# Delta-rule stage: the first pair's projection joins the stream of dense pieces, and the pairs' feature products sit one step later

## The chip, the cores and the metric

The kernel runs on one core of one Trainium2 chip. The metric is the time of one execution on the device in microseconds (us); less is better. A kernel is launched as one program for the five engines: TensorE (PE in the profile), VectorE (DVE), ScalarE (ACT), GpSimd (POOL) and SyncE (SP, which issues the loads of the weights). Each engine works through its own list of instructions in order, and the lists meet only at semaphores.

## What is computed

Two small language-model blocks, one after the other, on 512 tokens of width 1024. The change touches only the first layer's second mixer, an RWKV-7 group with 8 heads of 64:

```python
proj = xn @ ab_w_in[j]
y_a = gla_group(proj[..., :GLA_COLS], ...)
y_b = rwkv7_group(proj[..., GLA_COLS:], ...)      # r, w, k, v, a, g: 3*512 + 64 + 64 + 128 columns
h = h + concatenate([y_a, y_b]) @ w_mix_out[layer]
```

In that group each of the projected streams is mixed with its own value one token earlier (`mu`), and from r, k, v, the decay w and the rate a the delta rule is run over the tokens, in chunks of 64; its outcome is normalised by head, gated and multiplied by `w_mix_out`.

## The kernel before

The stage `rwkv` works in feature-major tiles of 128 features by 512 tokens. Two heads fill 128 partitions, so there are four pairs of heads, p = 0 to 3. All dense matmuls are made of three products (high by high, low by high, high by low halves of weights and activations): one block of 128 output features is 8 k-tiles by 3, so 24 matmuls of 128x512, or for the memory's keys and values of 128x256.

For each pair there are three generators, one next after another: features (6 steps: the tokens' shift, sigmoids, norm, decay, transposes), heads (11 steps: grams, the inverse of a triangle by squarings, applications) and tail (11 steps: the states' chain, normalisation, gate). `streams` interleaves three generators on every engine, in this order in each step: `chain(0)` (pairs 0, then 2), `chain(1)` (pairs 1, then 3, entered 14 steps later) and `dense()`. A step stands at the same place in the lists of TensorE, VectorE and ScalarE, so what an engine does in step n for pair 1 lies behind what it does in step n for pair 0, and behind both lies that step's dense part.

`dense()` spreads work that no chain waits for: the projections of pairs 1, 2 and 3 (`project`, three blocks each), the first add of outputs (`first`, out0: eight blocks of 3 matmuls) and the keys and values of the memory for the next layer (`blocks`, sixteen of 24 matmuls of 256 columns). With `fine=True` `fm_tensor` yields after every second k-tile, so that one piece is 6 matmuls, and four pieces are a block. The pieces before lie at steps 3 to 14 (pair 1), 17 to 28 (pair 2), 31 to 42 (pair 3), 43 to 50 (out0) and 52 to 67 (memory); steps 1, 2, 15, 16, 29, 30 and 51 have none. The projection of pair 0 is made whole ahead of `streams`.

PSUM has eight banks, handed out in rotation: chains use banks 0 to 4 (`of`), the dense stream bank 7 alone (`of_dense`), so each dense block waits until the result of the one before has been read out of bank 7. For a projection this is ScalarE's copy into one of the three tiles `raws` in `project_scalar`; for out0 it is VectorE's add onto `hT`.

Weights come through three raw slots (`wraw`), are rounded by ScalarE into `whi` (`W.round`) and have their rest made by VectorE into `wlo` (`W.rest`), two units ahead. A unit is 256 columns, or 128 for the last of a pair. `W.ready` waits for the rest.

In the features, TensorE makes w and a (`w`, `a`), the norm of k (`kk`), the transposes of v (`vT`), the bonus (`bonus`) and the transposes `adT`, `beT`, `keT`. Between them the other engines work in turn, each in order; on VectorE the second of the six steps has five instructions with the scan of the decay, the third has four with the shifts of r and v.

Of the kernel before, what the change touches and what calls it, by code (L numbers as in the profile page):

```python
# [1 line left out]

# [6 lines left out]
ALU = mybir.AluOpType  # L9
# [390 lines left out]
def build(nc, D, phases):  # L400
    ctx = ExitStack()
    with ctx:
# [112 lines left out]
        def fm_tensor(pe, S, units, src, made, N=T, of=range(8), fresh=None, fine=False, sum_at=2):  # L515


            for i, (name, parts, bn, blocks) in enumerate(units):
                u = W.take(name, parts, bn)
                early = fresh if i == 0 else None  # L520
                for group in [blocks] if fresh and i < 2 else [[b] for b in blocks]:
                    bs = [ps.take(*key, of=of) for key, _, _ in group]
                    for k in range(u.kts):
                        if early and k == sum_at:
                            early.sum(pe, of)
                        for (key, m0, m), b in zip(group, bs):
                            pe.wait_ge(early.raw(k) if early else made(k))
                            if k == 0:
                                pe.wait_ge(W.ready(name), ps.empty(*key))
                            i_ = mm3(pe, b[0:m, 0:N], u, k, m0, m0 + m, src[k], k == 0, k == u.kts - 1)  # L530
                            if k == u.kts - 1:
                                i_.then_inc(*up(S.P, *key, unit=name if key == blocks[-1][0] else None))
                                if early:
                                    S.P.mark("norm", "read", k)
                        if early and k < u.kts - 1:
                            i_.then_inc(*up(S.P, "norm", "read", k))
                        if fine and k % 2 and k < u.kts - 1:
                            yield
                    for _ in group:
                        yield  # L540
# [1385 lines left out]
        def rwkv(ends, nxt, l_kept):  # L1926
# [13 lines left out]
            for n in ("c16", "c16t", "coff", "c64s", "c64i", "cid", "bones"):  # L1940
# [6 lines left out]
                    for c in range(2)]  # L1947
# [3 lines left out]
            rest_mu = sml[:, 32:44]  # L1951
            u_lr = fm_units("lr", 256, [(Wi[:, 2064:2128], 0), (Wi[:, 3152:3216], 64), (Wi[:, 3216:3344], P)])
            u_p = [fm_units(f"rkv{p}", 384, [(Wi[:, o + P * p:o + P * p + P], P * n)
                                             for n, o in enumerate((1552, 2128, 2640))]) for p in range(4)]
            out0 = add_units("out0", [P], Wo[512:640, :])

            out = [(("out", "unit", b0), [(Wo[640:1024, b0:b0 + 512], 0)], 512, [(("out", b0 // P + m), m) for m in range(4)])
# [6 lines left out]
            ready = lambda k: NEVER  # L1964
            DECAY = -0.6065306597126334
            STEPS_F, STEPS_H, STEPS_T = 6, 11, 11
            HALVES = (slice(0, 64), slice(64, P))

            def chunk(c):
# [10 lines left out]
            def streams(q, features, heads, tail, project, first, blocks, last):  # L1980

                def chain(c):
                    if c:
                        yield from steps(14, iter(()))
                    for p in (c, c + 2):
                        yield from steps(STEPS_F, features(q, p))
                        yield from steps(STEPS_H, heads(q, p))
                        yield from steps(STEPS_T, tail(q, p))

                def dense():  # L1990
                    yield from steps(2, iter(()))
                    yield from steps(14, project(q, 1))
                    yield from steps(14, project(q, 2))
                    yield from steps(12, project(q, 3))
                    yield from steps(9, first(q))
                    yield from steps(16, blocks(q))
                    yield from last(q)

                together(chain(0), chain(1), dense())
# [9 lines left out]
            def tensor(pe):  # L2009
                pe.wait_ge(*ends())  # L2010
                for _ in fm_tensor(pe, S, u_lr, xs, ready, of=of):
                    pass
                pe.wait_ge(*(x[2].of("x") for x in loads_in))
                for _ in fm_tensor(pe, S, u_p[0], xs, ready, of=of):
                    pass
                streams(pe, features_tensor, heads_tensor, tail_tensor,
                        lambda q, p: fm_tensor(q, S, u_p[p], xs, ready, of=of_dense, fine=True),
                        lambda q: add_tensor(q, S, out0, [ys[0]], [P], lambda k: S.V.of("ys", 0), of=of_dense),
                        memory.tensor, last_tensor)
# [20 lines left out]
            def features_tensor(pe, p):  # L2040
                B = sets[p % 2]
                for r0, key in ((0, "w"), (64, "a")):
                    b = ps.take(key, p, of=of)
                    pe.wait_ge(S.A.of("tanh"), ps.empty(key, p))
                    pe.mm(b, lw2[r0:r0 + 64, p * P:(p + 1) * P], was[r0:r0 + 64, :]).then_inc(*up(S.P, key, p))
                b = ps.take("kk", p, of=of)
                pe.wait_ge(S.A.of("kk2", p), ps.empty("kk", p))
                pe.mm(b, cm["bones"], B["t2"]).then_inc(*up(S.P, "kk", p))
                yield
                yield  # L2050
                yield
                turned(pe, ("vT", p), B["v"], S.V.of("v", p))
                b = ps.take("bonus", p, of=of)
                pe.wait_ge(S.V.of("rk", p), ps.empty("bonus", p))
                pe.mm(b, cm["bones"], B["t2"]).then_inc(*up(S.P, "bonus", p))
                yield
                turned(pe, ("adT", p), B["lw"], S.V.of("ad", p))
                yield
                turned(pe, ("beT", p), B["a"], S.V.of("be", p))
                turned(pe, ("keT", p), B["t1"], S.V.of("ke", p))  # L2060

# [170 lines left out]
            def vector(dve):  # L2232
                dve.wait_ge(*ends())
                for r in raws:
                    dve.zero(r[:, 0:1]).then_inc(*up(S.V, "zeroed"))
                c = VCOL[("mu_r", None)]
                dve.ts(rest_mu, par[:, c:c + 12], -1.0, 1.0, ALU.mult, ALU.add).then_inc(*up(S.V, "rest"))
                for name, _, _, _ in u_lr:
                    W.rest(dve, name)
                for raw, mu, out, n in ((raws[0], par_col("mu_wa"), was, 0), (raws[1], par_col("mu_g"), gls, 1)):  # L2240
                    dve.wait_ge(S.V.own(), S.A.of("lr", n))
                    dve.tt(d1, raw[:, 0:T], raw[:, 1:T + 1], ALU.subtract).then_inc(*up(S.V))
                    dve.wait_ge(S.V.own())
                    dve.stt(out, d1, mu, raw[:, 1:T + 1], ALU.mult, ALU.add).then_inc(*up(S.V, "lr", n))
                dve.wait_ge(*(x[2].of("x") for x in loads_in))
                for _ in split_only(lambda name: W.rest(dve, name), u_p[0]):
                    pass
                streams(dve, features_vector, heads_vector, tail_vector, project_vector,
                        lambda q: add_vector(q, S, out0), memory.vector, last_vector)

# [7 lines left out]
            def project_vector(dve, p):  # L2258
                for name, _, _, blocks in u_p[p]:
                    W.rest(dve, name)  # L2260
                    for _ in range(4 * len(blocks)):
                        yield

            def features_vector(dve, p):
# [6 lines left out]
                def shift(out, n, *event):  # L2271

                    dve.wait_ge(S.A.of("own", n, p))
                    then(dve.stt(out, raws["rkv".index(n)][:, 0:T], par_col(f"mu_{n}", None, p), out, ALU.mult, ALU.add), *event)

                if p > 1:
                    dve.wait_ge(S.P.of("tail", p - 2), S.A.of("tail", p - 2))
# [122 lines left out]
            def scalar(act):  # L2400
# [8 lines left out]
                act.act(was[0:64, :], was[0:64, :], ACT.Tanh).then_inc(*up(S.A))  # L2409
                act.wait_ge(S.V.of("lr", 1))  # L2410
                act.act(gls, gls, ACT.Sigmoid).then_inc(*up(S.A, "tanh"))
                for _ in project_scalar(act, 0):
                    pass
                streams(act, features_scalar, heads_scalar, tail_scalar, project_scalar,
                        lambda q: add_scalar(q, S, out0), memory.scalar, last_scalar)

# [6 lines left out]
            def project_scalar(act, p):  # L2423
                for name, _, _, blocks in u_p[p]:
                    W.round(act, name)
                    for key, _, _ in blocks:
                        yield
                        yield
                        yield
                        act.wait_ge(S.P.of(*key), S.V.of("v", p - 1) if p else S.V.of("lr", 1), S.A.own())  # L2430
                        act.copy(raws[key[1]][:, 1:T + 1], ps.ap(*key)).then_inc(*up(S.A, *key, frees=key))
                        yield
# [1 line left out]
            def features_scalar(act, p):  # L2434
# [2 lines left out]

                def own(n):

                    i = "rkv".index(n)  # L2440
                    act.wait_ge(S.A.of(f"rkv{p}", i), S.V.of("rest"))
                    c = i * 4 + p
                    act.copy(B[n], raws[i][:, 1:T + 1], scale=rest_mu[:, c:c + 1]).then_inc(*up(S.A, "own", n, p))

                if p > 1:
# [11 lines left out]
                act.act(t2, ps.ap("kk", p), ACT.Ln, bias=eps_of(1e-12)).then_inc(*up(S.A, frees=("kk", p)))  # L2457
                act.wait_ge(S.A.own())
                act.act(t2, t2, ACT.Exp, scale=-0.5).then_inc(*up(S.A, "kknorm", p))
                own("r")  # L2460
                own("v")
                yield
                act.wait_ge(S.V.of("decay", p))
                act.tables(ACT.Exp)
                act.act(ep, a, ACT.Exp, scale=DECAY).then_inc(*up(S.A))
# [1604 lines left out]
```

## Time and profile before

| | us |
|---|---|
| median of 3 runs (3102.66 to 3105.78) | 3104.7 |
| the profiled execution | 3100.67 |
| its span | 3098.9 |
| TensorE busy in it | 2997.8 |
| VectorE, ScalarE, GpSimd busy | 1741.0, 1272.6, 318.4 |
| the stage of the change in it | 194 to 540 |

The span runs from the first to the last instruction of the profiled execution, and about 1.8 us of its time lie around it. Times of the profile are taken from that one execution. A matmul's end is modelled: in a row each is shown some 0.17 us longer than the distance to the next.

### The profile page before, as it was taken

The numbers are of one execution on the slowest core, as the hardware profiler recorded it, in microseconds if no ns is written. First come the engines' busy times: TensorE is split into PE (matmuls) and PEld (weight loads), VectorE is DVE, ScalarE is ACT, GpSimd is POOL, SyncE is SP. The second block draws the span as 40 slices with busy tenths as digits, with TensorE's granted clock in tenths as the row PEclk, the third lists the DMA queues.
The fourth block names the chain that finished last, engine by engine and source line by source line (L and its number), as shares of the span: only waits on it lengthen the run. The fifth ranks groups of instructions, "written<-read, shape, count | busy, mean of one in ns | idle before, by whom it ended". The sixth has DMA issues, their size and how long they took to land.

```text
span 3098.9 us, 41482 instructions
## 1 busy us (share of the span) xinstructions
PE 2997.8 (97%) x17696; PEld 2469.0 (80%) x17696; DVE 1741.0 (56%) x2154; ACT 1272.6 (41%) x1702; POOL 318.4 (10%) x285
## 2 busy tenths in 40 slices
PE   8988889999999999999999998999999999999999
PEld 5877678778888766778888775689998888878998
DVE  6444454547544775546544745676666453566665
ACT  5443333434322564433322545544444333344443
POOL 1010000100000100000000200124310000013240
PEclk9999999999999999999999999999999999999999
DMA  5341023223332311323332331233332222233331
GB/s 186 113 112 29 29 72 127 96 68 96 95 91 90 111 61 55 109 68 95 95 88 92 92 90 28 55 96 99 105 110 92 85 86 98 69 89 102 100 107 67
DMA packets 340104, 274.89 MB, mean 89 GB/s; under 512 B 28768, under 2 KB 308832, under 8 KB 339408
## 3 DMA queue, kind: packets, MB, share of 16 engines
q1 hardware_dynamic: 335552, 252.83, 27.3%
q0 software_dynamic: 4368, 19.41, 1.9%
q8 instruction: 139, 2.28, 0.3%
q14 instruction: 45, 0.37, 0.0%
HBM read 263.83 MB, written 8.39 MB: 88 GB/s over the span
## 4 chain that ended last, share of the span: by engine, by line
PE 87%; DVE 6%; ACT 5%; issue 2%; POOL 0%; DMA 0%; DVEq 0%; SPq 0%; ACTq 0%; POOLq 0%
PE ps L189 86%; ACT arena L203 2%; ACT whi L206 1%; DVE arena L212 1%; DVE arena L220 1%; DVE wlo L212 1%; PE ps L192 1%; DVE hT L212 1%; DVE xlo L220 0%; ACT L203 0%; POOL arena L212 0%; DVE sml L229 0%; ACT arena L206 0%; DVE split L212 0%; DMA arena<-in_x 0%
## 5 line engine op out<-in xcount | busy, mean ns | idle before, releaser
L189 PE MATMUL ps<-split,whi 128*128 128x512 f32 (+1 forms) x3008 | 888.2, 373 | 14.6 <-DVE hT L212 6.0
L212 DVE TENSOR_TENSOR wlo<-wraw,whi 128x2048 fp32r<-128x2048 f32 (+5 forms) x261 | 565.8, 2170 | 485.1 <-ACT whi L206 484.5
L189 PE MATMUL ps<-xhi,whi 128*128 128x512 f32 (+2 forms) x2040 | 765.4, 380 | 17.4 <-DVE xlo L212 7.1
L189 PE MATMUL ps<-xhi,wlo 128*128 128x512 f32 (+2 forms) x1984 | 741.9, 374 | 0.0
L189 PE MATMUL ps<-xlo,whi 128*128 128x512 f32 (+2 forms) x1944 | 730.1, 376 | 0.0
L189 PEld LDWEIGHTS ps<-split,whi 128*128 128x128 f32 x3008 | 548.8, 189 | 131.2 <-issue 25.0
L206 ACT ACTIVATE whi<-wraw 128x2048 fp32r<-128x2048 f32 (+5 forms) x261 | 457.0, 1754 | 337.6 <-PE ps L189 237.2
L189 PE MATMUL ps<-split,wlo 128*128 128x512 f32 (+1 forms) x1504 | 553.6, 368 | 0.0
L189 PEld LDWEIGHTS ps<-xhi,whi 128*128 128x128 f32 (+1 forms) x2040 | 381.8, 189 | 101.1 <-issue 14.4
L189 PEld LDWEIGHTS ps<-xhi,wlo 128*128 128x128 f32 (+1 forms) x1984 | 374.5, 189 | 69.1 <-issue 5.1
L189 PEld LDWEIGHTS ps<-xlo,whi 128*128 128x128 f32 (+1 forms) x1944 | 365.8, 188 | 68.4
L206 ACT ACTIVATE arena<-ps 128x512 f32<-128x512 f32 (+2 forms) x372 | 185.4, 507 | 453.6 <-PE ps L189 368.0
L189 PEld LDWEIGHTS ps<-split,wlo 128*128 128x128 f32 x1504 | 284.1, 189 | 48.2 <-issue 4.6
L189 PE MATMUL ps<-arena 64*64 64x64 f32 (+8 forms) x4118 | 297.0, 261 | 24.3 <-ACT arena L203 9.3
L212 DVE TENSOR_TENSOR hT<-hT,ps 128x512 f32<-128x512 f32 x264 | 181.1, 686 | 229.0 <-PE ps L189 218.6
L212 POOL TENSOR_TENSOR arena<-arena 128x512 f32<-128x512 f32 x78 | 106.7, 1371 | 1832.7 <-ACT arena L203 1831.8
L189 PEld LDWEIGHTS ps<-arena 64*64 64x64 f32 (+4 forms) x4118 | 212.2, 145 | 99.4 <-issue 52.4
L212 DVE TENSOR_TENSOR arena<-arena,ps 128x256 f32<-128x256 f32 (+4 forms) x256 | 132.2, 527 | 256.3 <-PE ps L189 196.5
L206 ACT ACTIVATE split<-arena 128x512 fp32r<-128x512 f32 (+4 forms) x200 | 153.1, 769 | 218.5 <-DVE arena L212 209.7
L203 ACT ACTIVATE arena<-arena 128x512 f32<-128x512 f32 (+4 forms) x188 | 114.8, 623 | 230.7 <-DVE arena L220 137.2
L212 DVE TENSOR_TENSOR split<-arena,split 128x512 fp32r<-128x512 f32 (+4 forms) x200 | 171.6, 874 | 64.1 <-ACT split L206 61.9
L212 DVE TENSOR_TENSOR arena<-arena 128x512 f32<-128x512 f32 (+3 forms) x200 | 135.4, 687 | 42.4 <-ACT arena L203 20.2
(132 smaller groups left out, 2430.6 us busy)
## 6 DMA issues: line engine op xcount, KB each, us to landing
wraw<-in_ffn_w_up SPq DMA_DIRECT2D x128, 512.0 KB, 5.2
wraw<-in_odd_w_in SPq DMA_DIRECT2D x24, 1024.0 KB, 5.1
wraw<-in_ffn_w_gate SPq DMA_DIRECT2D x44, 512.0 KB, 3.9
wraw<-in_ffn_w_down SPq DMA_DIRECT2D x20, 1024.0 KB, 5.2
wraw<-in_ffn_w_down SPq DMA_DIRECT2D x24, 768.0 KB, 4.4
wraw<-in_xattn_wkv SPq DMA_DIRECT2D x16, 1024.0 KB, 5.7
wraw<-in_xattn_wq SPq DMA_DIRECT2D x8, 1024.0 KB, 5.1
wraw<-in_xattn_wo SPq DMA_DIRECT2D x8, 1024.0 KB, 5.2
```

The source lines that it names most:

```text
L189: return self.e.matmul(out, lhsT, rhs, start=start, stop=stop, skip_group_check=True)
L192: return self.e.transpose(out, in_, ident)
L203: return self.e.activation(out, in_, f, bias=bias, scale=scale, accum_out=acc)
L206: return self.e.activation(out, in_, ACT.Copy, scale=scale)
L212: return self.e.tensor_tensor(out, a, b, op)
L220: return self.e.scalar_tensor_tensor(out=out, in0=a, scalar=s, in1=b, op0=op0, op1=op1)
```

## The change

The projection of pair 0 is no longer made ahead of `streams` but as the first part of `dense()`. The pieces are dealt by a table `PIECES`, which says for each step how many pieces of one k-tile it takes: 8 (a block) in steps 1, 2 and 3; 2 in steps 4 to 15 (pair 1), 17 to 28 (pair 2) and 30 to 41 (pair 3); out0 in 42 to 49; the memory in 52 to 67. `chain(0)` begins one step later; `chain(1)` begins in step 15 as before, so it follows 13 steps behind. The blocks of a pair come as k, r, v instead of r, k, v. In `features_tensor` w and a stay in the first step; `kk` moves to the second, `bonus` to the fifth, and `adT` to the sixth, with `beT` and `keT`. For pair 0 ScalarE makes its own part of r and v one step later.

```diff
-                        if fine and k % 2 and k < u.kts - 1:
+                        if fine and k < u.kts - 1:
                             yield
...
-                                             for n, o in enumerate((1552, 2128, 2640))]) for p in range(4)]
+                                             for n, o in enumerate((2128, 1552, 2640))]) for p in range(4)]
...
+            STEPS_F, STEPS_H, STEPS_T, LATER = 6, 11, 11, 13
+            PIECES = (8, 8, 8) + (2,) * 12 + (0,) + (2,) * 12 + (0,) + (2,) * 12 + (1,) * 8 + (0, 0) + (1,) * 16
...
                 def chain(c):
+                    yield from steps(1, iter(()))
                     if c:
-                        yield from steps(14, iter(()))
+                        yield from steps(LATER, iter(()))
...
                 def dense():
-                    yield from steps(2, iter(()))
-                    yield from steps(14, project(q, 1))
-                    yield from steps(14, project(q, 2))
-                    yield from steps(12, project(q, 3))
-                    yield from steps(9, first(q))
-                    yield from steps(16, blocks(q))
+                    units = itertools.chain(project(q, 0), project(q, 1), project(q, 2), project(q, 3), first(q), blocks(q))
+                    for n in PIECES:
+                        for _ in range(n):
+                            next(units)
+                        yield
+                    next(units, None)
                     yield from last(q)
...
                 pe.wait_ge(*(x[2].of("x") for x in loads_in))
-                for _ in fm_tensor(pe, S, u_p[0], xs, ready, of=of):
-                    pass
                 streams(pe, features_tensor, heads_tensor, tail_tensor,
...
                     pe.mm(b, lw2[r0:r0 + 64, p * P:(p + 1) * P], was[r0:r0 + 64, :]).then_inc(*up(S.P, key, p))
+                yield
                 b = ps.take("kk", p, of=of)
...
                 yield
                 yield
-                yield
                 turned(pe, ("vT", p), B["v"], S.V.of("v", p))
+                yield
                 b = ps.take("bonus", p, of=of)
...
                 yield
                 turned(pe, ("adT", p), B["lw"], S.V.of("ad", p))
-                yield
                 turned(pe, ("beT", p), B["a"], S.V.of("be", p))
...
                 for name, _, _, blocks in u_p[p]:
                     W.rest(dve, name)
-                    for _ in range(4 * len(blocks)):
+                    for _ in range(8 * len(blocks)):
                         yield
...
-                        yield
-                        yield
-                        yield
+                        yield from pause(7)
                         act.wait_ge(S.P.of(*key), S.V.of("v", p - 1) if p else S.V.of("lr", 1), S.A.own())
...
-                own("r")
-                own("v")
+                if p:
+                    own("r")
+                    own("v")
                 yield
+                if not p:
+                    own("r")
+                    own("v")
                 act.wait_ge(S.V.of("decay", p))
```

VectorE and ScalarE lose their calls for pair 0 ahead of `streams` in the same way, and the tiles of `raws` are looked up as "krv".

## Rows read from the trace of the kernel before

**Rows 1.** The page: the span, and busy time, share and instructions of TensorE.
```profile
span 3098.9 us, 41482 instructions
...
PE 2997.8 (97%) x17696; PEld 2469.0 (80%) x17696; DVE 1741.0 (56%) x2154; ACT 1272.6 (41%) x1702; POOL 318.4 (10%) x285
```

**Rows 2.** Windows, all engines: stretch, its length, busy us (instructions), granted clock, DMA.
```profile
194.00:540.00 346.00, 308.26 (x4344) 252.70 (x4344) 164.73 (x239) 125.81 (x176) 15.03 (x28) 0.96 0.21 65
540.00:3098.90 2558.90, 2512.62 (x12304) 2069.21 (x12304) 1474.80 (x1798) 1059.12 (x1408) 281.02 (x216) 0.99 0.29 87
```

**Rows 3.** Windows of TensorE in the stage: stretch, length, busy us, granted clock, DMA.
```profile
205.00:221.60 16.60, 16.60 (x76) 1.00 0.25 64
221.60:242.10 20.50, 12.95 (x51) 0.83 0.29 78
242.10:276.00 33.90, 33.90 (x660) 1.00 0.07 18
276.00:305.00 29.00, 21.53 (x262) 0.89 0.06 19
...
333.00:335.10 2.10, 1.10 (x34) 1.00 0.55 191
...
341.20:373.20 32.00, 22.97 (x288) 0.89 0.11 34
...
412.50:443.40 30.90, 22.72 (x325) 0.89 0.26 92
...
469.50:478.00 8.50, 6.74 (x90) 0.80 0.44 141
```

**Rows 4.** Waits of TensorE, 190 to 540: total us, times, longest.
```profile
PE ps L189 <- ACT arena L203: 9.3, 4, 3.3
PE ps L189 <- DVE arena L212: 7.8, 5, 3.5
PE ps L192 <- DVE arena L212: 6.1, 3, 2.8
PE ps L192 <- DVE arena L220: 4.6, 1, 4.6
```

**Rows 5.** Timeline of TensorE at pair 1's features: start, us, instruction [idle before].
```profile
272.97 3.02 PE L189 MATMUL ps<-arena 64*64 64x128 f32 x36
277.86 4.65 PE L189 MATMUL ps<-arena 128*128 128x512 f32 x34 [1.87 <-ACT arena L203]
283.31 2.75 PE L189 MATMUL ps<-arena 64*64 64x64 f32 x80 [0.79 <-DVE arena L212]
...
301.06 1.43 PE L192 MATMUL ps<-ident,arena 128*128 128x128 f32 x8 [2.45 <-DVE arena L212]
```

**Rows 6.** Timeline of TensorE: a dense piece's first matmul, and the gram behind it.
```profile
243.86 0.50 PE L189 MATMUL ps<-xhi,whi 128*128 128x512 f32 x1
...
245.44 1.91 PE L189 MATMUL ps<-arena 64*64 64x64 f32 x64
```

**Rows 7.** Timeline of ScalarE at pair 0's features.
```profile
216.71 1.91 ACT L206 ACTIVATE whi<-wraw 128x2048 fp32r<-128x2048 f32 x1
...
226.04 1.28 ACT L197 ACT_TABLE_LOAD   x1 [1.21 <-PE ps L189]
...
228.59 1.32 ACT L206 ACTIVATE arena<-arena,sml 128x512 f32<-128x512 f32 x2
```

**Rows 8.** Timeline of VectorE at pair 0's features.
```profile
218.65 2.29 DVE L212 TENSOR_TENSOR wlo<-wraw,whi 128x2048 fp32r<-128x2048 f32 x1 [6.52 <-ACT whi L206]
...
224.27 0.69 DVE L212 TENSOR_TENSOR arena<-arena 128x512 f32<-128x512 f32 x1
...
227.26 0.69 DVE L212 TENSOR_TENSOR arena<-arena 128x512 f32<-128x512 f32 x1
229.33 0.75 DVE L220 SCALAR_TENSOR_TENSOR arena<-arena,par 128x512 f32<-128x512 f32 x1 [1.38 <-ACT arena L206]
230.00 1.28 DVE L212 TENSOR_TENSOR arena<-arena 128x512 f32<-128x512 f32 x2
```

More of the change, by code:

```diff
@@ L1 @@
 from contextlib import ExitStack
+import itertools
 import numpy as np
@@ L2050, in features_tensor @@
                 yield
+                turned(pe, ("vT", p), B["v"], S.V.of("v", p))
                 yield
-                turned(pe, ("vT", p), B["v"], S.V.of("v", p))
                 b = ps.take("bonus", p, of=of)
@@ L2245, in vector @@
                 dve.wait_ge(*(x[2].of("x") for x in loads_in))
-                for _ in split_only(lambda name: W.rest(dve, name), u_p[0]):
-                    pass
                 streams(dve, features_vector, heads_vector, tail_vector, project_vector,
@@ L2273, in shift @@
                     dve.wait_ge(S.A.of("own", n, p))
-                    then(dve.stt(out, raws["rkv".index(n)][:, 0:T], par_col(f"mu_{n}", None, p), out, ALU.mult, ALU.add), *event)
+                    then(dve.stt(out, raws["krv".index(n)][:, 0:T], par_col(f"mu_{n}", None, p), out, ALU.mult, ALU.add), *event)
                 if p > 1:
@@ L2411, in scalar @@
                 act.act(gls, gls, ACT.Sigmoid).then_inc(*up(S.A, "tanh"))
-                for _ in project_scalar(act, 0):
-                    pass
                 streams(act, features_scalar, heads_scalar, tail_scalar, project_scalar,
@@ L2438, in own @@
                 def own(n):
-                    i = "rkv".index(n)
+                    i = "krv".index(n)
                     act.wait_ge(S.A.of(f"rkv{p}", i), S.V.of("rest"))
-                    c = i * 4 + p
+                    c = "rkv".index(n) * 4 + p
                     act.copy(B[n], raws[i][:, 1:T + 1], scale=rest_mu[:, c:c + 1]).then_inc(*up(S.A, "own", n, p))
```

## Prediction

> **What bounds the kernel.** I read the page first: TensorE is busy for 97% of the span [rows 1], so time is won only where it stands still or runs slowly. The windows by stage come next: from 540 on it is busy for 2512.6 of 2558.9 us at a granted clock of 0.99, while the stage of the change loses 346.0 - 308.3 = 37.7 us and has a clock of 0.96 [rows 2]. Whatever this stage gives back reaches the end whole, since everything behind it is TensorE's own work.
>
> Then the stage in pieces [rows 3]. The projection of pair 0 and the lone heads of pair 0 (242.1 to 276.0) have no idle time: a dense piece in each step is enough there. The idle time lies in six stretches: 20.50 - 12.95 = 7.55 at pair 0's features, 7.47 at pair 1's, 1.00 at 333, 9.03 at pair 2's, 8.18 at pair 3's, 1.76 at 472; together 35.0. They are waits of a few us on ScalarE and VectorE, the longest 4.6 for a transpose [rows 4]. [Rows 5] show the kinds at pair 1: kk waits 1.87 for the square of k (w and a, a table load, two sigmoids and a square lie in between, and no piece does), the group G/S waits 0.79, and beT waits 2.45 for the products behind the bonus.
>
> A second loss hides in the busy time. In five of these stretches the granted clock is 0.83, 0.89, 0.89, 0.89 and 0.80 [rows 3]. With two levels, 1.0 (2.4 GHz) and 0.5 (1.2 GHz), the time at the low one is 2 x (1 - clock) x length = 7.0 + 6.4 + 7.0 + 6.8 + 3.4 = 30.6, and work in it takes double, so at most 15.3 is lost. The row at 277.86 is one case: kk and the 32 matmuls of X2 take 4.65, where the row before (X1, also 32, with w and a) takes 3.02, so 1.6 was lost behind the wait of 1.87 [rows 5]. I count eight such slow spells (two each for pairs 1 to 3, one for pair 0, one at 472) at 1.4, below the 1.9 that 15.3 / 8 allows since part of the low time is idle: 11.2 us.
>
> **Part 1, entry of pair 0.** Prices: a block 16.60 / 3 = 5.5 [rows 3], a piece between other work 245.44 - 243.86 = 1.6 [rows 6], w and a 1.1, kk and bonus 1.1 each, four transposes 0.6. Before, from 205.05: three blocks, w and a, then the waits, up to 242.1. After, k is made by 210.5 and copied by 211.4, under the last ScalarE work on the low-rank part and w and a. r is made from 211.7 to 217.1; own part of k, shift, sigmoids and square end at about 214.2, so kk starts at 217.1 without waiting, and v runs from 218.1 to 223.5. Two waits of before (2.21 and most of the 4.60) thus have 11 us of blocks over them. What is late next is the first piece of pair 1. Its unit is rounded by ScalarE only in step 3, behind table load, Ln and Exp (1.28 + 0.7 + 0.6 after kk at 218.1), so from 220.8 for 1.91, and VectorE then needs 2.29 [rows 7, 8]: ready at 225.1, a wait of 1.6. v's copy ends at 224.2, its own part at 225.5; VectorE's third step (shift of r 0.75, two products 1.28, shift of v 0.75 [rows 8]) ends at 227.85, and vT, reached at 226.6, waits 1.25. Then piece, bonus at 230.05, piece, adT; the chain from the bonus (product, exponential, two products, be) takes 3.5, of which piece and adT cover 2.2: beT waits 1.25. End 237.4 against 242.1, with idle time 4.1 for 7.55.
>
> **Part 2, pair 1.** Counted from the start of step 15: X0 and MM 2.9, w and a to 4.0, piece to 5.6, X1 to 7.5. The square ends at 7.4 (copy of MM, own k, table, sigmoids, square), so kk doesn't wait: the step's delay has put a piece and X1 into the 1.87. Next VectorE is late. Its list is applied X1 (8.25), the second step's five instructions (3.7 from [rows 8], 224.27 to 227.95), applied X2 at 13.35; TensorE has kk, X2 and a piece, to 12.1, so G/S waits 1.25 where it waited 0.79. vT comes just in time at 16.1 and the bonus doesn't wait. beT is worse covered than I would like: one piece, a state's step and adT instead of two pieces; but the product of v and bonus no longer lies behind a state's copy of the next step. By the same chain beT waits 1.7 instead of 2.45. Sum 3.0 for 7.47.
>
> **Part 3, pair 2.** Step 30 has w and a, X2 of pair 1 and now a piece, where steps 29 and 30 had none: kk2 is there at 6.0 after step 29's start and TensorE comes to kk at 7.05. The 3.33 goes. The 3.49 (G/S waited for applied X2, which lay behind five instructions in the same step of VectorE) goes as well: with the shift these five come in the step after X2's. Left are 0.45 before X2, 0.3 before a state's step and 1.0 before beT: 1.75 for 9.03.
>
> **Part 4, pair 3.** Here a piece is an out0 block of about 0.9, and the next waits for VectorE's add. By the same walk: kk 0.5, pieces 0.7, G/S 0.5, beT 2.1: 3.8 for 8.18.
>
> **Part 5, the banks.** The 1.00 at 333 and the 1.76 at 472 come from the rotation over five banks: MT takes the bank of `gate`, which VectorE frees in that very step behind three instructions. One step later, it is the second half of X0 that gets it, with M, MT, a piece and half of X0 ahead, some 4.8 us, against 3.7 for root and three instructions. Both go.
>
> **The edits that cost.** Smaller counts per yield change no instruction. Pair 0's blocks are cut apart by w, a and kk: two changes of kind at 0.2 (a piece of 6 takes 1.6 where 6 of 24 in a block take 1.4), 0.5. No DMA is added; the raw slots are freed at most 4 us later, and their next use is a pair's projection away. The read-back of the memory starts at pair 3's last block, one step earlier. Own parts of r and v move for pair 0 alone, included above.
>
> **The sum.** Idle time 4.1 + 3.0 + 1.75 + 3.8 = 12.7 instead of 35.0: 22.3 less. Of eight slow spells I leave two, behind the waits of 2.1 and 1.7, since 1.87 had one [rows 5]: 8.4 less. Cuts 0.5 more. 30.2 us in all. The profiled execution took 3100.67, 1.8 more than its span and 4.0 less than the median of the runs; I take the difference off each: 3070.5 and 3074.5.
>
> Bounds: all 35.0 and 11.2 gone would be 3058. The walk is exact only where the lists are, and small errors add up on VectorE; my own range for this case is 3067 to 3083.
>
> The Trainium skill (TensorE: Matmul & The Clock Gate, "HAM oscillation") advises to arrange work so that TensorE stays warm, and says that a wait can make the work behind it run at half rate. The row at 277.86 agrees, with 4.65 for 3.0 us of work. Without the clock's share the sum would be 21.8 instead of 30.2.
>
> **Rivals.**
> A, the clock stays low (chance 0.14). The stretches still hold four or five waits above 1.2 us and many small matmuls, and if each has its slow spell, the 8.4 stays and the gain is 22: 3082.7. For it: the low spells came behind waits as short as 1.76. Against: the 7.5 us of idle time in a stretch shrink to 2 to 4. The Trainium skill has a rule of this kind (same page, "A second HAM failure mode: psum-queue depth-cycling"): brief idle times between groups that cycle through banks make the clock swing. The 34 us with pieces in each step at a clock of 1.00 [rows 3] don't show it for this rotation.
>
> B, VectorE's list becomes the chain (0.20). Each of my walks ends with VectorE or ScalarE at most 2 us from TensorE. If about 9 us of waits come back elsewhere with two more slow spells (3), the gain is 18: 3086.5. For it: the engine that frees beT has a fixed chain of 3.5 behind the bonus, now with one piece over it. Against: VectorE is busy for only 164.7 of 346 [rows 2].
>
> C, it doesn't do what it says (0.04): the chains' latency, not their place, sets the stage's length, so that waits only move a step on; within 6 us of before, 3104.7. Against: the lone stretches without any wait.
>
> D, slower (0.03), by one mechanism: bank 7. Pair 0's blocks now go through it too, and a block's copy stands in ScalarE's list behind the chains' waits of that step. If the twelve projection blocks each waited, the price is 12 x w, and it turns the 30 us gained, and 6 more, only from w = 3.0 us on; at w = 4 the time is 3122. Against: the nine blocks of before go by the same bank, and the longest waits name none for it [rows 4].
>
> The forecast has 0.59. Faster by over 0.2% (6.2 us, about what a measurement here can tell from none) holds it, A and B: 0.93; same 0.04; slower 0.03. The range takes in A and most of B: 3066 to 3088.
>
> **What would show it.** In the profile after: the stage from 194 is some 30 us shorter and the rest is as long as before; kk at none of the four pairs waits over 0.6; a wait of 1 to 2 us before pair 1's first piece for `wlo`, and one before vT; beT waits 1 to 2 at each pair; no waits beside the gate; the stage's clock at 0.98 or more. I am wrong if ScalarE's copies out of bank 7 appear as releasers (D), if the waits sum to over 20 us (B), or if the stage's clock stays at 0.97 with small waits (A).

## The result and the profile after

The changed kernel takes 3070.4 us (median of 4 runs, 3069.81 to 3075.32) against 3103.68 of the kernel before beside it: a ratio of 0.9898, 95% interval 0.9883 to 0.9913. The forecast was 3074.5, in a range of 3066 to 3088. The profiled execution of the changed kernel is the longest of its four, 3075.32.

The page of the kernel after, span and engines (answers to [rows 1]):

```profile
span 3073.5 us, 41491 instructions
...
PE 2989.0 (97%) x17696; PEld 2463.2 (80%) x17696; DVE 1740.0 (57%) x2154; ACT 1273.2 (41%) x1702; POOL 318.3 (10%) x285
```

The same matmuls, and TensorE is busy for 8.8 us less. To compare stages without their surroundings, I take the windows from the first matmul of the stage to its last, all engines. First the kernel before:

```profile
194.20:538.70 344.50, 308.21 (x4344) 252.63 (x4344) 163.40 (x234) 125.70 (x175) 15.03 (x28) 0.96 0.21 64
```

and the kernel after:

```profile
196.30:513.10 316.80, 296.63 (x4344) 244.11 (x4344) 163.19 (x235) 126.18 (x175) 15.03 (x28) 0.99 0.23 70
```

Both hold 4344 matmuls. The stage is 27.7 us shorter, and that has two parts: idle time 344.50 - 308.21 = 36.3 became 316.80 - 296.63 = 20.2, which is 16.1 less, and busy time fell by 11.6 although no matmul was taken out. The second part is the clock, 0.96 and 0.99. The stage begins 2.1 us later in the trace of after. From its end on, the two traces take 3098.9 - 538.7 = 2560.2 and 3073.5 - 513.1 = 2560.4 us, so the same. The 2.1 us come from work that the change doesn't touch, 1.5 of them behind one wait: in both traces TensorE waits 2.00 us for weights at about 160 us, and only in the trace of after does slow work follow. Windows of TensorE there, before and then after:

```profile
158.00:168.00 10.00, 8.23 (x68) 1.00 0.87 239
```

```profile
158.00:168.00 10.00, 8.00 (x54) 0.83 0.80 216
```

So the two profiled executions differ by 27.7 - 2.1 - 0.2 = 25.4 us, and the medians by 33.3. One execution of each kernel is traced; where the other 8 us lie, no trace shows. The stage's 27.7 us alone give a ratio of 0.9911, which lies in the interval.

Windows of TensorE in the kernel after, at the features of pairs 0 to 3 and beside the gate of step 55 (answers to [rows 3]):

```profile
226.20:239.50 13.30, 9.05 (x44) 1.00 0.45 120
...
276.00:297.00 21.00, 17.19 (x234) 0.92 0.09 27
...
334.80:357.30 22.50, 19.98 (x270) 1.00 0.15 48
...
386.60:420.00 33.40, 25.18 (x385) 1.00 0.29 96
...
443.00:452.50 9.50, 9.50 (x117) 1.00 0.39 127
```

Idle time: 4.25 at pair 0, 3.8 at pair 1, 2.5 at pair 2, 8.2 in the window of pair 3 (1.0 of it, at 387.59, belongs to pair 2's heads), none at the gate. One window alone has a clock under 1.00, and the stretches between the five have 1.00 too. The waits of TensorE in the stage (answers to [rows 4]):

```profile
PE ps L193 <- DVE arena L213: 7.4, 4, 2.3
PE ps L190 <- DVE arena L213: 3.9, 4, 1.6
PE ps L190 <- DVE hT L213: 3.6, 2, 2.4
PE ps L190 <- DVE arena L210: 1.8, 4, 0.7
PE ps L190 <- ACT xl L207: 1.2, 5, 0.3
PE ps L190 <- DVE wlo L213: 1.2, 1, 1.2
PE ps L193 <- DVE arena L221: 1.1, 1, 1.1
```

ScalarE's sigmoids and squares, 9.3 us in [rows 4], have left the list: kk waits at none of the pairs. In the timeline of TensorE (answers to [rows 5]) the longer waits stand in brackets. The rows with x8 are the transposes beT and keT of pairs 0 to 3 in turn, and 279.62 is the group G/S, the last matmuls of a pair's heads:

```profile
227.32 0.50 PE L190 MATMUL ps<-xhi,whi 128*128 128x512 f32 x1 [1.22 <-DVE wlo L213]
230.06 0.66 PE L193 MATMUL ps<-ident,arena 128*128 128x128 f32 x4 [1.07 <-DVE arena L221]
236.92 1.26 PE L193 MATMUL ps<-ident,arena 128*128 128x128 f32 x8 [2.05 <-DVE arena L213]
...
279.62 0.56 PE L190 MATMUL ps<-arena 64*64 64x64 f32 x12 [1.61 <-DVE arena L213]
...
292.84 1.44 PE L193 MATMUL ps<-ident,arena 128*128 128x128 f32 x8 [1.86 <-DVE arena L213]
...
295.36 0.63 PE L190 MATMUL ps<-xhi,whi 128*128 128x512 f32 x1
...
356.08 1.26 PE L193 MATMUL ps<-ident,arena 128*128 128x128 f32 x8 [1.19 <-DVE arena L213]
...
387.59 0.62 PE L190 MATMUL ps<-arena 64*64 64x64 f32 x14 [1.01 <-DVE arena L213]
394.68 0.50 PE L190 MATMUL ps<-split,whi 128*128 128x512 f32 x1 [1.16 <-DVE hT L213]
...
404.01 0.51 PE L190 MATMUL ps<-split,whi 128*128 128x512 f32 x1 [2.42 <-DVE hT L213]
...
418.19 1.26 PE L193 MATMUL ps<-ident,arena 128*128 128x128 f32 x8 [2.28 <-DVE arena L213]
```

The waits for beT at all four pairs and for vT are where the walk had put them. The row at 295.36 is one dense matmul of 0.63 behind the wait of 1.86, where such rows elsewhere say 0.39: the one slow spell (a stretch at the low clock level) that is left. Its window:

```profile
294.00:297.00 3.00, 3.00 (x12) 0.50 0.03 5
```

The rows at 394.68 and 404.01 are out0 pieces of pair 3, which wait for VectorE's add; VectorE's own timeline shows why:

```profile
391.73 2.29 DVE L213 TENSOR_TENSOR wlo<-wraw,whi 128x2048 fp32r<-128x2048 f32 x1 [1.11 <-ACT whi L207]
393.94 0.68 DVE L213 TENSOR_TENSOR hT<-hT,ps 128x512 f32<-128x512 f32 x1
394.54 1.28 DVE L210 COPY arena<-ps 128x512 f32<-128x512 f32 x2
...
399.48 0.69 DVE L213 TENSOR_TENSOR arena<-arena 128x512 f32<-128x512 f32 x1
...
403.26 0.69 DVE L213 TENSOR_TENSOR hT<-hT,ps 128x512 f32<-128x512 f32 x1
```

In step 42 the rest of the memory's first weight unit (2.29) stands ahead of the first add, and from there VectorE hardly pauses until 403.95, the end of the add for which the 2.42 was waited.

### The profile page after: what moved, and what is told of

Read it like the earlier page. It is cut to its first block, busy times and chain, and to the rows that moved or that the text cites. A ratio compares the mean times of both kernels' runs of the same rounds, so it can differ in the third digit from the quotient of the medians.

```text
span 3073.5 us, 41491 instructions
## 1 busy us (share of the span) xinstructions
PE 2989.0 (97%) x17696; PEld 2463.2 (80%) x17696; DVE 1740.0 (57%) x2154; ACT 1273.2 (41%) x1702; POOL 318.3 (10%) x285
## 3 DMA queue, kind: packets, MB, share of 16 engines
q1 hardware_dynamic: 335552, 252.83, 27.5%
q8 instruction: 139, 2.28, 0.3%
## 4 chain that ended last, share of the span: by engine, by line
PE 87%; DVE 6%; ACT 5%; issue 2%; POOL 0%; DMA 0%; DVEq 0%; SPq 0%; ACTq 0%; POOLq 0%
PE ps L190 86%; ACT arena L204 2%; ACT whi L207 1%; DVE arena L213 1%; DVE arena L221 1%; DVE wlo L213 1%; PE ps L193 1%; DVE hT L213 1%; ACT L204 0%; DVE xlo L221 0%; POOL arena L213 0%; DVE sml L230 0%; ACT arena L207 0%; DVE split L213 0%; ACT split L207 0%
## 5 line engine op out<-in xcount | busy, mean ns | idle before, releaser
L190 PE MATMUL ps<-arena 64*64 64x64 f32 (+8 forms) x4118 | 288.2, 256 | 7.4 <-DVE arena L213 4.7
```

The costliest lines, as they stand in the source:

```text
L190: return self.e.matmul(out, lhsT, rhs, start=start, stop=stop, skip_group_check=True)
```

## The experiments

Lengths of the stage are taken from the profiled execution of each run, from its first matmul to the first of the next stage: 347.2 before, 319.5 after (194.16 to 541.37, 196.26 to 515.79). The executions of one kernel differ by 2 to 10 us, so the medians don't tell a microsecond apart. The waits in the stage do: where nothing ahead of them was changed, they repeat from trace to trace within 0.1 us. Slow spells don't repeat: the wait of 1.86 or 1.87 for beT at pair 1 is followed by one in the traces of the changed kernel and of e6, and by none in those of e5, e7 and e13. So each stage length is read in two parts, busy and idle, from its first matmul to its last; another 2.7 us, the wait of the next stage's first matmul, complete the length. A difference of busy time is one of slow spells, and for these the one traced execution is only a sample. In the changed kernel a piece is one k-tile, 3 matmuls; in the kernel before it is 6.

### Which part carries the gain

Four kernels undo one part of the change, or do one part alone.

```diff
# e1_early: the changed kernel, TensorE's products at their old steps
-                yield
                 b = ps.take("kk", p, of=of)
...
                 yield
                 yield
+                yield
                 turned(pe, ("vT", p), B["v"], S.V.of("v", p))
-                yield
                 b = ps.take("bonus", p, of=of)
...
                 turned(pe, ("adT", p), B["lw"], S.V.of("ad", p))
+                yield
                 turned(pe, ("beT", p), B["a"], S.V.of("be", p))
```

> The changed kernel with TensorE's feature products put back to their old steps (kk in the first step, bonus in the fourth, adT in the fifth). Theory (covers decide, each part gives a share): kk stands right behind w and a again, while its square ends 2.5 us later at pair 0 and about 3.4 later at pairs 1 and 3 and 3.0 at pair 2; with some slow spells behind these waits the time is 12 to 20 us above the changed kernel's 3070.4, near 3086. Rival (the projection under the entry and the one step of distance give the gain, the products' place nothing): within 4 us of 3070.

Measured: 3098.26, 0.999 of before (0.9981 to 1.0), stage 346.5. The theory had the direction and the places, but the loss is 27 us where it named 12 to 20; the rival is out. Of the 27, 15.3 are idle time and 11.7 slow spells. Two rows of its timeline of TensorE, kk at pairs 1 and 3:

```profile
277.10 2.07 PE L190 MATMUL ps<-arena 128*128 128x512 f32 x2 [3.34 <-ACT arena L204]
...
415.27 1.60 PE L190 MATMUL ps<-arena 128*128 128x512 f32 x2 [4.20 <-ACT arena L204]
```

The waits for kk are longer than before (3.34 and 4.20 for 1.87 twice), and kk itself takes 2.07 and 1.60 for 1.1. Without the later products nothing is left of what the other parts give.

```diff
# e2_late_only: the kernel before with the changed features_tensor
# e3_distance_only: the kernel before with
                 def chain(c):
+                    yield from steps(1, iter(()))
                     if c:
-                        yield from steps(14, iter(()))
+                        yield from steps(13, iter(()))
# e4_ahead: the changed kernel with
-            PIECES = (8, 8, 8) + ...
+            PIECES = (0, 0, 0) + ...
...
+                for _ in fm_tensor(pe, S, u_p[0], xs, ready, of=of):
+                    pass
                 streams(pe, ...
```

> The kernel before with only the feature products one step later. Theory: the waits for kk at pairs 1 to 3 (1.87, 3.33, 1.87) get X1 over them and mostly go, that for G/S at pair 2 (3.49) and the two beside the gate's bank (1.00, 1.76) stay; about 10 us faster than before, 3094, with 23 to 28 us of idle time in the stage. Rival (waits only move a step on): within 4 us of 3103.7 and 35 us idle.

> The kernel before with only chain(0) one step later, so that chain(1) follows 13 steps behind. Theory: the waits beside the gate's bank (1.00, 1.76) and VectorE's five instructions ahead of the applied X2 (3.49) go, kk keeps its waits at pair 0 and gets pieces or X2 behind it, not over it; about 6 us faster than before, 3098. Rival (the distance is the main part of the gain): 3085 or less. Second rival (distance does nothing alone): 3103.

> The changed kernel with pair 0's projection made whole ahead of the streams again, k first. Theory: only the entry gets longer, by the 4.7 us that my walk gave to it and up to 3 for a slow spell: 3075 to 3078; the waits of pairs 1 to 3 stay as in the changed kernel (1.61, 1.86, 1.19, 2.42, 2.28). Rival (the blocks over pair 0's chain are the main part): 3085 or more.

| kernel | median | ratio to before (95%) | stage | busy, idle in it |
|---|---|---|---|---|
| e1_early | 3098.26 | 0.999 (0.9981 to 1.0) | 346.5 | 308.3, 35.5 |
| e2_late_only | 3088.66 | 0.995 (0.9935 to 0.9965) | 333.0 | 302.6, 27.7 |
| e3_distance_only | 3103.72 | 0.9999 (0.9989 to 1.0009) | 344.0 | 303.9, 37.4 |
| e4_ahead | 3084.34 | 0.9939 (0.9924 to 0.9954) | 326.3 | 299.8, 23.8 |

The later products alone shorten the stage by 14.2, more than the 10 of the theory. The step of distance alone is no gain, where I had said 6: the median is that of before, and idle time is 37.4 for 36.3. It removes the waits beside the gate's bank (there is one of 1.00 at pair 2's heads instead) and the 3.49, but makes kk's longer (3.34 at pairs 1 and 3) and vT's at pair 0 (5.94 for 4.60). The traced stage is 3.2 shorter by busy time alone, which the median doesn't bear out. Both together, with k first and the fine table (neither tried by itself), are e4: 20.9, more than 14.2 + 3.2. The projection on top gives 6.8 in the stage (3.6 idle, 3.2 slow spells), within the 4.7 plus a slow spell of its theory, but e4's median is 13.9 above the changed kernel's 3070.4, and not in the 3075 to 3078 named. The two profiled executions (3083.79 and 3075.32) are only 8.5 apart. Most of the rest, 4.9, is that the changed kernel's traced execution lies that much above its own median, and where in the kernel no trace shows. The parts aren't additive: with everything but the products (e1) 0.7 is left.

### What the clock costs

```diff
# e9_fill: the kernel before; results are overwritten by the matmuls that follow
+            def fill(pe, b, n):
+                for _ in range(n):
+                    pe.mm(b[:, 0:256], cm["bones"], gls[:, 0:256])
...
                 b = ps.take("kk", p, of=of)
-                pe.wait_ge(S.A.of("kk2", p), ps.empty("kk", p))
+                pe.wait_ge(ps.empty("kk", p))
+                fill(pe, b, (3, 3, 5, 3)[p])
+                pe.wait_ge(S.A.of("kk2", p))
```

> The kernel before with matmuls of 256 columns added, whose results are overwritten: 3, 3, 5 and 3 of them ahead of kk at pairs 0 to 3, 7 ahead of vT at pair 0, 5 ahead of the group G/S at pair 1, 4 each ahead of beT at pairs 1 and 3. They fill the waits with work and change no chain. Theory (work behind a wait runs at 1.2 GHz, eight spells, 11 us): the granted clock of the stage rises from 0.96 to 0.98 or more and the stage is 6 to 10 us shorter though nothing useful was moved. Rival (the clock costs little, the gain of the change is its waits alone): the stage's length stays within 2 us of 347.2, or grows by what overhangs.

Measured: 3094.18, ratio 0.998 (0.997 to 0.999); the stage takes 339.9, so 7.3 less, with 34 fp32 matmuls more (each counts twice in the trace, 4412 for 4344) and no useful one moved. The window of its stage, all engines:

```profile
194.40:531.60 337.20, 316.12 (x4412) 259.51 (x4412) 163.44 (x237) 125.75 (x175) 15.04 (x28) 0.98 0.21 66
```

The granted clock is 0.98 for 0.96, the theory holds and the rival is out. Idle time fell from 36.3 to 21.1, since the added matmuls stand in it; that alone shortens nothing, so the 7.3 us come from useful matmuls at the full clock. It is the second part of the gain by itself, but not its whole size: the medians differ by 7.0, some slow spells are left, and what the added matmuls may delay isn't separated. The Trainium skill (TensorE: Matmul & The Clock Gate, "HAM oscillation") calls for work arranged so that the engine stays warm; by that rule the trace agrees.

### The waits that are left

```diff
# e5_rest_later: the changed kernel; rounding and rest of the memory's first unit
# moved from the first out0 block to the last (VectorE's part; ScalarE's alike)
+            def first_vector(dve):
+                for name, _, _, blocks in out0:
+                    for key, m in blocks:
...
+                        if m == 7:
+                            W.rest(dve, name)
+                        yield
```

> The changed kernel, with the rounding and the rest of the memory's first weight unit moved from step 42 to step 49 (ScalarE 1.90, VectorE 2.29). Theory (pair 3's waits of 1.16, 0.33 and 2.42 come from that rest, which my walk left out of VectorE's list): these three fall from 3.9 to about 1.2, near my walk, and the stage gets 2 to 3 us shorter than the changed kernel's 319.5. Rival (they come from the out0 adds queued behind the second step's five instructions): the 2.42 stays over 2 and the stage's length within 0.7.

Measured: 3075.06, ratio 0.9916 (0.9901 to 0.9931), stage 319.4 for 319.5. The three waits fell from 3.9 to 2.0 (0.55 and 1.44), as the theory said, but nothing was gained, for a wait of 2.12 came in step 50. They stayed above the 1.2 of the theory: the rest explains 1.9 of the 3.9. First its timeline of TensorE, then that of VectorE:

```profile
423.08 1.09 PE L190 MATMUL ps<-arena 64*64 64x64 f32 x30 [2.12 <-DVE arena L210]
```

```profile
420.60 2.29 DVE L213 TENSOR_TENSOR wlo<-wraw,whi 128x2048 fp32r<-128x2048 f32 x1
422.81 0.22 DVE L210 COPY arena<-ps 128x64 f32<-128x64 f32 x1
```

The rest now stands before the copy of a state (0.22), for which TensorE's next state step waits. In the two places tried, place decides who pays, not whether.

```diff
# e6_round_sooner: the changed kernel, features_scalar
                 yield
+                if not p:
+                    W.round(act, u_p[0][1][0])
                 act.wait_ge(S.P.of("kk", p))
```

> The changed kernel, with the rounding of pair 1's first unit placed in ScalarE's list ahead of pair 0's kk norm instead of behind it. Theory (the wait of 1.22 ahead of pair 1's first piece is that unit's rest): it falls to 0.1 or to the copy of v (0.6), the stage is 0.6 to 1.5 us shorter. Rival (the norm gets late by 1.9 and the transposes wait longer): the stage is as long or longer.

Measured: 3074.04, ratio 0.9914 (0.9899 to 0.9928), stage 319.5. The wait of 1.22 became 0.78, now for ScalarE's copy of v out of bank 7, and vT's grew from 1.07 to 1.54. The rival holds in the length: vT starts 33.8 us after the stage's first matmul in both kernels, so the chain of v sets the time and TensorE only reaches its wait earlier.

```diff
# e7_deal: the changed kernel with another table
-            PIECES = (8, 8, 8) + (2,) * 12 + (0,) + (2,) * 12 + (0,) + (2,) * 12 + ...
+            PIECES = (8, 8, 8) + (2, 2, 4) + (2,) * 7 + (1, 1) + (0,) + (2, 2, 4) + (2,) * 7 + (1, 1) + (0,) + (2, 2, 2, 2, 4) + (2,) * 5 + (1, 1) + ...
```

> The changed kernel with another table: four pieces instead of two in the step ahead of beT (steps 6, 19 and 34), one each instead of two in the last two steps of that projection. Theory (beT waits because one piece lies over a chain of 3.5 us behind the bonus): beT's waits of 2.05, 1.86 and 1.19 shrink by 1.4 each and the lone heads' steps bear the thinner pieces: stage 3 to 4.5 us shorter. Rival (what is taken from steps 14 and 15, 27 and 28, 40 and 41 comes back as waits there): within 1 us of the changed kernel.

Measured: 3071.19, ratio 0.9909 (0.9894 to 0.9923), stage 315.9, 3.6 less than the changed kernel. beT fell from 2.05 to 0.68 at pair 0 and from 1.19 to nothing at pair 2, but at pair 1 it is 1.87 as before, though 12 dense matmuls now lie behind the bonus instead of 6. VectorE's timeline there, first of the changed kernel, then of e7:

```profile
290.44 0.23 DVE L210 COPY arena<-ps 128x64 f32<-128x64 f32 x1 [0.97 <-PE ps L190]
290.77 1.29 DVE L213 TENSOR_TENSOR arena<-arena 128x512 f32<-128x512 f32 x2
```

```profile
288.63 0.23 DVE L210 COPY arena<-ps 128x64 f32<-128x64 f32 x1 [2.34 <-PE ps L190]
288.96 1.29 DVE L213 TENSOR_TENSOR arena<-arena 128x512 f32<-128x512 f32 x2
```

The product of v and the bonus is long done; VectorE waits 2.34 for TensorE, to copy pair 0's state, and the four products for beT stand behind that copy. The state's step stands behind the added pieces on TensorE. So at pairs 1 and 3 the chain before beT doesn't begin at the bonus but at the state's step of the same step, and no piece ahead of it can cover it. The thin steps cost 0.55 before kk at pair 1 and 0.7 more at the gate's bank. The wait for beT led to the next three.

```diff
# e10_order: the changed kernel, TensorE's list alone
-                together(chain(0), chain(1), dense())
+                together(*((chain(0), dense(), chain(1)) if features is features_tensor
+                           else (chain(0), chain(1), dense())))
# e11_order_deal: the same with
+            PIECES = (8, 8, 8) + (2, 2, 4) + (2,) * 7 + (1, 1) + (0,) + (2, 2, 1, 3) + (2,) * 8 + (0,) + (2, 2, 2, 2, 4) + (2,) * 5 + (1, 1) + ...
# e12_order_deal_rest: e11 with e5's edit
```

> The changed kernel, with TensorE's list alone interleaved as chain(0), dense, chain(1). The run with other pieces left pair 1's wait for beT at 1.87, because VectorE's products for beT stand behind its copy of pair 0's state, which waits for the state's step on TensorE, and that stood behind the added pieces. Theory: with the piece between the state's step and beT, the waits at pairs 1 and 3 (1.86, 2.28) shrink by a piece, to about 0.3 and 1.4, the one slow spell goes too, and the stage is 2.5 to 4 us shorter than 319.5. Rival (a piece ahead of chain(1) delays pair 1's and 3's other products, which were just in time, and as much comes back): 319 to 320.

> The order of the run before this one and a table with four tiles ahead of beT for pairs 0 and 2 (steps 6 and 34) and three between the state's step and beT for pair 1 (step 20). Theory (each wait is covered where its chain starts): beT at pair 0 about 0.7, pair 1 none, pair 2 none; stage 313 to 315 us, and the kernel 5 us below the changed one, 3065. Rival (the thin steps and the gate's bank give it back, as 0.55 and 0.7 of the run with other pieces did): 316 or more.

> The same, and the memory's first rest in step 49. Theory (the rest costs its 2.29 us wherever it stands among chains that VectorE serves just in time, as in the run that moved it alone): the stage is within 0.7 us of the run before. Rival: with the pieces now ahead of pair 3's products, the moved rest frees 2 us.

| kernel | median | ratio to before (95%) | stage | busy, idle in it |
|---|---|---|---|---|
| e10_order | 3090.81 | 0.9966 (0.9954 to 0.9978) | 339.9 | 305.7, 28.8 |
| e11_order_deal | 3089.23 | 0.996 (0.9946 to 0.9973) | 333.2 | 300.3, 27.5 |
| e12_order_deal_rest | 3089.45 | 0.9964 (0.9952 to 0.9977) | 336.8 | 304.3, 27.1 |

Theories and rivals missed; e11's rival has the number right (316 or more), but not for its reason. beT at pair 1 did fall (1.19 in e10, 0.53 in e11) and at pair 3 it is 0.86, but the stage is 20.4 us longer in e10. Up to pair 1's tail it keeps level with the changed kernel (the first 96 matmuls of pair 1's tail start 148.5 us after the stage's first matmul in one, 148.6 in the other). The loss comes behind. It has three parts: 8.6 of idle time, 9.0 of slow spells (granted clock 0.96), and 2.7 more wait at the next stage's first matmul. The window of e10's stage, TensorE:

```profile
194.40:528.90 334.50, 305.69 (x4344) 0.96 0.22 66
```

Three releasers in e10's waits had 1.2, 3.6 and 2.7 in the changed kernel:

```profile
PE ps L190 <- ACT xl L207: 8.5, 9, 2.8
...
PE ps L190 <- DVE hT L213: 5.7, 4, 2.2
PE ps L190 <- DVE xlo L213: 5.4, 1, 5.4
```

`xl` is the target of ScalarE's copy of a memory block out of bank 7, `hT` that of VectorE's add; the wait for `xlo` is the one at the next stage. A copy stands last in its engine's step, behind that of chain(1). With the piece moved ahead of chain(1) on TensorE, ScalarE's part of chain(1) in that step waits for matmuls that now come behind the piece, and the copy waits with it. So chain(1)'s matmuls no longer run while the bank is read out; they had been its cover. The longest case in e10, TensorE and then ScalarE, where a rounding of 1.90 stands ahead of the copy as well:

```profile
467.18 0.58 PE L190 MATMUL ps<-xhi,whi 128*128 128x256 f32 x1 [2.77 <-ACT xl L207]
```

```profile
464.46 0.60 ACT L207 ACTIVATE arena<-ps 128x512 f32<-128x512 f32 x1 [6.12 <-PE ps L190]
464.95 1.90 ACT L207 ACTIVATE whi<-wraw 128x2048 fp32r<-128x2048 f32 x1
466.75 0.37 ACT L207 ACTIVATE xl<-ps 128x256 f32<-128x256 f32 x1
```

The new order also moves the trap instead of removing it. At pair 2 the wait for beT is 1.86 in e10 and in e11 (1.19 in the changed kernel), though e11 has four pieces in the step ahead. VectorE in e11 says why, just as in e7 at pair 1:

```profile
352.16 0.23 DVE L210 COPY arena<-ps 128x64 f32<-128x64 f32 x1 [2.31 <-PE ps L190]
352.49 1.29 DVE L213 TENSOR_TENSOR arena<-arena 128x512 f32<-128x512 f32 x2
```

Now it is chain(1)'s state step (pair 1's) that stands behind the pieces, and pair 2's products for beT behind its copy.

In e12 the moved rest again makes a state copy's wait (3.27), but the waits for adds fall as much: idle time is 27.1 for e11's 27.5 and the medians are equal, so its theory holds there. The 3.6 more in the traced stage are slow spells, of which these two executions don't tell whether the rest causes them.

```diff
# e13_table: the changed kernel, its own order, a third table
+            PIECES = (8, 8, 8) + (2, 2, 4) + (2,) * 5 + (1, 1, 2, 2) + (0,) + (2,) * 12 + (0,) + (2, 2, 2, 2, 4, 1, 1) + (2,) * 5 + ...
```

> The changed kernel with its own order and a third table: four tiles ahead of beT for pairs 0 and 2 alone (where the chain starts at the bonus), the thin steps moved to 12 and 13, and 35 and 36, pair 2's pieces as in the changed kernel. Theory: beT waits about 0.7 at pair 0 and nothing at pair 2 as with the first other table, while the 0.55 before kk and the 0.7 more at the gate's bank don't come: stage 314.5 to 315.5 us, 4 to 5 below the changed kernel's. Rival (thin steps cost wherever they are): 316 or more.

Measured: 3070.11 (3069.64 to 3072.61), ratio 0.9903 (0.9886 to 0.9919), stage 315.3. The theory holds in the stage: beT 0.68 at pair 0, none at pair 2, no wait ahead of kk, and 1.01 at the gate's bank. In the whole the median of 3070.1 can't be told from the changed kernel's 3070.4; the 4.2 us of its stage (3.6 of them idle time) are less than the executions of one kernel differ by.

## Why the prediction held, step by step

**The bound.** Right: it is TensorE's list in this stage, nothing behind the stage changed length, and the two losses named (idle and slow) are the two that shrank.

**The sum.** Its two terms were off in opposite directions. Idle time was to fall by 22.3 and fell by 16.1; the clock was to give 8.4, with 0.5 off for the cuts, so 7.9, and busy time fell by 11.6. Together 27.7 for 30.2 in the stage. The medians fell by more than either, 33.3, and that the measured 3070.4 lies below the forecast of 3074.5 is no merit of the sum: the profiled execution, forecast at 3070.5, took 3075.32, the slowest of its four. Seven of the eight slow spells went instead of six: of the two that I left, the one behind pair 1's beT stayed (a wait of 1.86) and the one behind pair 3's (2.28) didn't come. Which wait has the one spell isn't fixed, so that it was pair 1's is luck: in e5 it is behind pair 3's beT (2.29), in e7 and e13 behind the wait for an add (2.44). The rest of the difference is the price of a spell: 11.6 over seven is 1.7, not 1.4.

**Part 1, the entry.** Waits of 1.22 for the weights' rest (1.6 forecast), 1.07 for vT (1.25) and 2.05 for beT (1.25): 4.3 for 4.1. The bonus chain took 3.9 (bonus ends at 233.05, beT starts at 236.92), not 3.5. e4 puts the part's worth in the stage at 6.8.

**Part 2, pair 1.** 3.8 for 3.0: G/S 1.61 for 1.25, 0.33 for a state, beT 1.86 for 1.7. The size was near, its reason was wrong: I had taken the bonus as the start of the chain, and e7 showed that it is the state's step.

**Part 3, pair 2.** 2.5 for 1.75, and the shift of the five instructions against X2 did what the walk said.

**Part 4, pair 3.** The term that failed. 7.2 where 3.8 was forecast, little less than the 8.2 of before: the walk left the rest of the memory's first unit (2.29, in step 42) out of VectorE's list, so the out0 pieces waited 1.16 and 2.42 for their adds, not 0.7. e5 shows that this rest makes 1.9 of these waits, and that it costs as much at the next place; the remaining 1.5 over the forecast have no experiment.

**Part 5, the banks.** Half right: the waits beside `gate` at pairs 1 and 3 went, but the distance of 13 made pair 2's MT the one that takes that bank, with a wait of 1.01 (387.59) where nothing was forecast. The five parts miss by 0.2, 0.8, 0.8, 3.4 and 1.0, together the 6.2 of idle time that stayed. I had looked for a release in the very step of the taking; here it is in the step before, and late by VectorE's queue.

**Rivals.** A (clock stays low) is refuted by 0.99, and the rule for cycles through banks (the Trainium skill, TensorE: Matmul & The Clock Gate, "A second HAM failure mode: psum-queue depth-cycling") has nothing here that bears it out: four of the five windows with bank 7's rotation in them have 1.00. B took place in small: 6.2 us of the expected idle time stayed with VectorE, of the 9 that it set. C is out. D is out for this kernel, but e10 shows its mechanism: let bank 7's copies lose their cover, and the waits for ScalarE's copies go from 1.2 to 8.5. They are one part of the 20 us that e10 loses; slow spells are another.

## What to carry to other kernels

With several in-order lists that are interleaved by steps, walk each engine's list with everything in it, weights' splits too; the instruction that was left out is behind the largest miss. A filler belongs between the last thing that the late chain itself waits for and its user, which may be an unrelated copy ahead of it in the queue. Where a stall of one to four microseconds recurs, count its slow spell as well: here two fifths of the stage's gain (11.6 of 27.7) was matmuls that ran at full clock again. And split a measured difference into idle and busy time before explaining it by a wait: in e3, e10 and e12 much of it was clock.

## What the runs showed of the hardware

Dense matmuls behind a wait of 1.86 took 0.63 a row for 0.39 elsewhere, at a granted clock of 0.50 (1.2 GHz) for 1.00 (2.4 GHz), while matmuls behind 2.05, 2.28 and 2.42 in the same trace kept the full clock. A wait's length alone doesn't say whether a slow spell follows, and neither does its place in the program: the same wait of 2.00 near 160 us, in code that is the same, was followed by slow work in the trace of after and by none in that of before. The number was steadier than the place: one slow spell in the stage in each of the traces of after, e5, e6, e7 and e13. And matmuls whose results nobody reads shortened a stage by 7.3 us.
